# The low parts of the weights made by DVE alone, without POOL's quarter

**Profiler page.** One profiled execution on the slowest core, in us unless ns is written; L12 is line 12 of the kernel. 1 busy time (PEld: TensorE's weight loads), 2 busy tenths in 40 slices (PEclk: granted clock), 3 DMA queues, 4 the chain that ended last, 5 costly groups with the idle time before them and its releaser, 6 DMA issues.

```text
span 903.0 us, 6902 instructions; the slowest of 8 cores (895.7 to 903.0 us)
## 1 busy us (share of the span) xinstructions
PE 673.5 (75%) x2350; PEld 499.9 (55%) x2350; DVE 688.4 (76%) x461; ACT 550.8 (61%) x426; POOL 731.2 (81%) x287
## 2 busy tenths in 40 slices
PE   2464999996877578958776687776787798876783
PEld 1343887874654456636554465554565575554562
DVE  4869759698699879869557866667866799765995
ACT  5553445568588466659455775555765676665782
POOL 4898646487799879949889988889888999995795
PEclk9576788887999776868677877777777788887896
DMA  8998669999699988979899999999999999999971
GB/s 280 276 346 279 224 217 303 331 323 325 236 300 353 342 295 270 326 272 307 268 302 317 306 300 307 294 314 313 312 301 299 310 331 348 339 336 337 343 229 23
DMA packets 41289, 267.18 MB, mean 296 GB/s; under 512 B 6812, under 2 KB 7324, under 8 KB 9320
## 3 DMA queue, kind: packets, MB, share of 16 engines
q1 hardware_dynamic: 41176, 266.63, 90.1%
q10 hardware_dynamic: 80, 0.13, 0.1%
HBM read 266.22 MB, written 0.52 MB: 295 GB/s over the span
## 4 chain that ended last, share of the span: by engine, by line
POOL 41%; PE 21%; DVE 18%; ACT 9%; DMA 6%; issue 4%; SPq 0%; DVEq 0%; ACTq 0%
POOL w_lo L422 38%; PE bank L1116 13%; DVE w_lo L712 9%; ACT w_hi L495 8%; DMA raw<-weights 6%; PE bank L1110 5%; PE bank L1112 2%; POOL rest_sq L434 1%; POOL w_lo L418 1%; DVE ya_t L920 1%; DVE mix L926 1%; PE bank L1155 1%; DVE h L968 1%; DVE rest_g L722 0%; DVE yb_t L924 0%
## 5 line engine op out<-in xcount | busy, mean ns | idle before, releaser
L422 POOL TENSOR_TENSOR w_lo<-raw,w_hi 128x512 fp32r<-128x512 f32 x247 | 682.3, 2789 | 132.8 <-ACT w_hi L495 132.6
L712 DVE TENSOR_TENSOR w_lo<-raw,w_hi 128x1536 fp32r<-128x1536 f32 x247 | 525.5, 2159 | 89.5 <-ACT w_hi L495 89.0
L495 ACT CAST w_hi<-raw 128x2048 fp32r<-128x2048 f32 x247 | 460.6, 1903 | 85.6 <-PE bank L1110 34.0
L1116 PE MATMUL bank<-w_lo,h_s 128*128 128x512 f32 x416 | 146.1, 478 | 86.9 <-POOL w_lo L422 82.8
L1116 PEld LDWEIGHTS bank<-w_lo,h_s 128*128 128x128 f32 x416 | 92.5, 236 | 131.6 <-issue 114.7
L515 ACT COPY shift<-bank 64x512 f32<-64x512 f32 x58 | 33.7, 583 | 210.6 <-PE bank L1116 209.3
L1116 PE MATMUL bank<-w_hi,h_s 128*128 128x512 f32 x416 | 138.5, 459 | 1.2 <-issue 1.2
L1116 PEld LDWEIGHTS bank<-w_hi,h_s 128*128 128x128 f32 x416 | 94.7, 231 | 23.5 <-issue 1.9
L1116 PE MATMUL bank<-w_lo,own_s 128*128 128x512 f32 x192 | 65.3, 470 | 41.7 <-POOL w_lo L422 33.9
L1116 PE MATMUL bank<-w_hi,own_s 128*128 128x512 f32 x192 | 64.8, 469 | 26.0 <-ACT w_hi L495 26.0
L1116 PEld LDWEIGHTS bank<-w_lo,own_s 128*128 128x128 f32 x192 | 41.5, 229 | 62.0 <-issue 45.2
(11 more groups left out here) (184 smaller groups left out, 552.0 us busy)
## 6 DMA issues: line engine op xcount, KB each, us to landing
raw<-weights SPq DMA_DIRECT2D x247, 1024.0 KB, 10.0
raw<-weights SPq DMA_DIRECT2D x12, 256.0 KB, 8.4
raw<-x_win SPq DMA_DIRECT2D x1, 1024.0 KB, 13.6
raw<-x_rest SPq DMA_DIRECT2D x1, 1024.0 KB, 18.5
raw<-x_own SPq DMA_DIRECT2D x1, 512.0 KB, 5.1
h<-x_tok SPq DMA_DIRECT2D x1, 512.0 KB, 12.6
rope_kt<-rope_k SPq DMA_DIRECT2D x1, 256.0 KB
bias<-rpb SPq DMA_DIRECT2D x16, 16.0 KB
```

Source lines behind the costliest of these rows:

```text
L422: nc.gpsimd.tensor_tensor(w_lo[:, slot, DVE_COLS:], raw[:, slot, DVE_COLS:], w_hi[:, part, DVE_COLS:].bitcast(F32), ALU.subtract).then_inc ...
L495: nc.scalar.copy(w_hi[:, n % SPLIT], raw[:, slot]).then_inc(hi_ready, 1)
L712: nc.vector.tensor_tensor(w_lo[:, slot, 0:DVE_COLS], raw[:, slot, 0:DVE_COLS], w_hi[:, part, 0:DVE_COLS].bitcast(F32), ALU.subtract).then_ ...
L1116: ins = nc.tensor.matmul(bank[:, acc_bank(a)], stationary[NAMES[u]][:, k].rearrange("p s t -> p (s t)"), moving, start=begins, stop=ends)
```

**Old kernel.**

- time, median of 3 runs: 902.95 us (901.44 to 903.09)
- profiled execution, slowest core: span 903.0 us (cores 895.7 to 903.0)
- PE busy: 673.5 us (75%)
- DVE busy: 688.4 us (76%)
- ACT busy: 550.8 us (61%)
- POOL busy: 731.2 us (81%)
- DMA: 267.18 MB, mean 296 GB/s

**Task.**

```python
xn = rmsnorm(h, g_pre_mix)
proj = xn @ w_in                       # qa ka va qb kb vb gate_a gate_b
ya = neighbourhood_attention(qa, ka, va, rpb) @ w_branch_a
yb = gqa_attention(axial_rope(rmsnorm(qb)), axial_rope(rmsnorm(kb)), vb) @ w_branch_b
mix = (sigmoid(gate_a) * ya + sigmoid(gate_b) * yb) @ w_out
h = h + rmsnorm(mix, g_post_mix)
g, u = split(rmsnorm(h, g_pre_ffn) @ w_ffn_in)     # d_ff 5632
h = h + rmsnorm((silu(g) * u) @ w_ffn_out, g_post_ffn)
h = h + rmsnorm(sigmoid(h @ w_ple_gate) * (p_l @ w_ple), g_ple)
```

**Change tried.** DVE subtracts all 2048 columns of each chunk in one instruction, and all 512 columns of each piece in the last three chunks. POOL makes no low parts any more, its two semaphores are gone, and TensorE waits for DVE alone. POOL keeps its small tasks: the folds of the squares, the roots, the bias mask and one block of the output. The casts of ACT, the loads and the matmuls are as they were. Cut to its core:

```diff
-DVE_COLS = 1536
+DVE_COLS = SUBS * N
...
-TAIL_DVE = 352
+TAIL_DVE = N
...
-            def split_to(c):
-                while split_next[0] <= min(c, CHUNKS - 1):
-                    n = split_next[0]
-                    slot, part = slot_of("w", n), n % SPLIT
...
-                    pool.wait_ge(hi_ready, n + 1)
-                    nc.gpsimd.tensor_tensor(w_lo[:, slot, DVE_COLS:], raw[:, slot, DVE_COLS:],
-                                            w_hi[:, part, DVE_COLS:].bitcast(F32), ALU.subtract).then_inc(lo_pool, 1)
...
-            split_to(CHUNKS - 1)
             root(EMB)
...
                             pe.wait_ge(tail_dve, tail_tile(n, i) + 1)
-                            pe.wait_ge(tail_pool, tail_tile(n, i) + 1)
...
                     pe.wait_ge(lo_dve, n + 1)
-                    pe.wait_ge(lo_pool, n + 1)
                     products(n, 1).then_inc(chunk_used, 1)
```

More of the change, by code:

```diff
@@ L290, in build @@
         tail_landed = [sem(f"tail_landed{i}") for i in range(TAIL * SUBS)]
-        tail_high, tail_dve, tail_pool = sem("tail_high"), sem("tail_dve"), sem("tail_pool")
-        hi_ready, lo_dve, lo_pool, chunk_used = sem("hi_ready"), sem("lo_dve"), sem("lo_pool"), sem("chunk_used")
+        tail_high, tail_dve = sem("tail_high"), sem("tail_dve")
+        hi_ready, lo_dve, chunk_used = sem("hi_ready"), sem("lo_dve"), sem("chunk_used")
         shifted, acc_read = sem("shifted"), sem("acc_read")
@@ L406, in _ @@
             nc.gpsimd.memset(minus_half[:], -0.5).then_inc(consts_set, 1)
-            split_next = [0]
-            def split_to(c):
-                while split_next[0] <= min(c, CHUNKS - 1):
-                    n = split_next[0]
-                    slot, part = slot_of("w", n), n % SPLIT
[L413 to L420, removed]
-                    pool.wait_ge(hi_ready, n + 1)
-                    nc.gpsimd.tensor_tensor(w_lo[:, slot, DVE_COLS:], raw[:, slot, DVE_COLS:],
-                                            w_hi[:, part, DVE_COLS:].bitcast(F32), ALU.subtract).then_inc(lo_pool, 1)
             def fold_rows(n):
@@ L438, in _ @@
             fold_rows(OWN_X)
-            split_to(2)
             fold_rows(WIN_X)
-            split_to(4)
             fold_rows(REST_X)
-            split_to(ENDS[first("qb") + 1] + AHEAD)
             pool.wait_ge(consts_set, 2)
@@ L451, in _ @@
                                     ALU.add).then_inc(bias_masked, 1)
-            split_to(ENDS[first("qb") + 1] + 1 + AHEAD)
             pool.wait_ge(qb_var_set, 1)
             nc.gpsimd.tensor_tensor(qb_rstd[0:OWN], qb_var[0:OWN], minus_half[0:OWN], ALU.pow).then_inc(qb_root, 1)
-            split_to(ENDS[first("kv")] + 1 + AHEAD)
             pool.wait_ge(kb_var_set, 1)
@@ L463, in root @@
                                         minus_half[0:OWN, 0:1], ALU.pow).then_inc(root_ready, 1)
-            split_to(ENDS[first("out") + FB - 1])
             root(MIX)
-            split_to(ENDS[first("out") + FB - 1] + 3)
             root(PRE_FFN)
-            split_to(ENDS[first("ffn_out") + FB - 1])
             root(FFN)
-            split_to(CHUNKS - 1)
             root(EMB)
```

**Effect.** Run time went down by 7.5%.

The changed kernel took 834.62 us (median; 832.75 to 836.07) against 903.02 us for the kernel before (with a fourth run beside the three in the table): a ratio of 0.925, with a 95% interval of 0.923 to 0.927. That is 68 us less, and the time lies inside the predicted range of 832 to 888 us, near its lower end.

A forecast was written before the change was run, and what follows sets the result against it. The prediction took POOL to pace the kernel before and the weight stream to bound it after: 814 us of stream plus about 20 us at the end and about 20 us between 100 and 150 us gives 854 us, range 832 to 888 us.

The forecast's parts named there:

- Step 1: Long stretches of ordinary chunks: POOL's 512-column subtraction, 2789 ns mean, sets the pace, 38% of the span; TensorE idles for it.
- Step 2: DVE's subtraction per chunk: growing from 1536 to 2048 columns, its shortest time of 1.76 us scales to 2.35 us.
- Step 3: DVE's total: 580 us of subtractions plus 163 us of unchanged other work, about 743 us, need not set the pace.
- Step 4: Weight stream: it takes over the pace, needing 814 us for the same bytes at the same rate.
- Step 5: Whole kernel: 814 us of stream plus about 20 us and about 20 us gives 854 us, nearly 5% less.
- The two allowances of 20 us: Time added to the stream's 814 us: about 20 us at the end, about 20 us between 100 and 150 us.
- The one for the end: End of the kernel: about 20 us added because the last slices move next to nothing.
- The one for the stretch from 100 to 150 us: Between 100 and 150 us: about 20 us added because TensorE is full and the stream drops to 220 GB/s.
- The rival for a slower kernel: DVE, in order: at 2.88 us its work is 874 us, waits for ACT's shift delay splits, about 925 us; slower 0.07.

**Why the prediction was right, and where it was off.**

**The main cause.** POOL's subtraction and DVE's subtraction, each reading two tensors from SBUF, did not run side by side but took turns. POOL's instruction of 512 columns takes 1.27 us when nothing is in its way and took 2.79 us at the mean; DVE's of 1536 columns takes 1.74 us and took 2.16 us. In turns a chunk cost at least 1.27 + 1.74 = 3.01 us; DVE alone does all 2048 columns in 2.29 us. The 3.01 us alone would still fit into the 3.34 us that a chunk takes after the change (834.6 us over 250 chunks). It was 3.6 us before because the turns were uneven: POOL's instruction took up to 8.7 us, and other work of DVE was held too. How these add up to 3.6 us was not worked out. The number that shows it: with DVE making everything and POOL doing a useless subtraction of 512 columns per chunk that TensorE waits for, the kernel took 982.6 us; with two POOL fills in its place, which read nothing, last 1.05 us together and are waited for just the same, it took 834.4 us, the time of the changed kernel (834.6 us). With the useless subtraction and nobody waiting for it, the kernel took 902.7 us, as before the change. With that load gone, the weight stream sets the pace: its queue went from 90.1% to 95.9% of the span.

The Trainium skill, page "SBUF — State Buffer", section "SBUF: two separate sides", describes this as a port pair shared by VectorE and GpSimd, "an exclusive lock, not a bandwidth split", which a VectorE instruction with two SBUF inputs contends for only against a GpSimd one that reads SBUF. The runs agree: the reading instruction had a mean of 2.97 us (1.04 us at its shortest), the writing one never took over 0.54 us, and DVE sums with one input in PSUM took the same time before and after (682 and 676 ns). That it is the reading, and nothing else in which a fill differs from a subtraction, no run here shows by itself.

**Step 1, POOL paces the kernel and TensorE waits for it: right, with half of the reason missing.** The prediction read the mean of 2.79 us as POOL's own pace, while it counted DVE's excess over its shortest instruction as POOL's disturbance. The disturbance went both ways. Had 2.79 us been POOL's own speed, POOL's work without anyone waiting for it should have cost nothing; it cost all of the 68 us (902.7 us), by estimate some 42 us through DVE and 26 us through one wait for a root behind POOL's backlog. In that same run, while DVE stood still, POOL did 25 of these subtractions at 1.24 us each. A second result that is merely late, 2.6 us after the high part and held by nobody, took 857.4 us, so that lateness alone is worth about 23 us.

**Step 2, DVE's instruction grows to 2.35 us: right.** It measured 2.29 us at the mean, with a median of 2.29 us. Taking the shortest instruction as the undisturbed one was what kept the estimate from the mean's 2.88 us.

**Step 3, DVE's other work stays at 163 us, 743 us in all: too high.** It fell to 688.7 - 560.6 = 128 us. DVE's other instructions with two inputs in SBUF had been held by POOL as well: a gate product of 64x512 went from 1765 to 676 ns. DVE took over a third more columns per chunk and was busy as long as before, 688 us. (The 743 us over 250 chunks are 2.97 us, not 2.98.)

**Step 4, the stream takes over: right.** ACT's waits for the weights rose from 27 to 136 us, and the stream's share of the chain that ended last from 6% to 40%. With DVE relieved of a further 128 us, by leaving out a quarter of the low parts, the kernel took 821.6 us: 13 us for 128, so DVE is not what limits it, though it still contributes.

**Step 5, the sum of 814 + 20 + 20 = 854 us: 19 us too high.** This is the term that was mis-sized, or rather two of its three parts. (854 us is also 5.4% less than 903 us, not "nearly 5%".) The queue's busy time was taken over as 0.901 x 903 = 814 us, and it came to 0.959 x 834.3 = 800 us for the same 266.63 MB: the rate while busy rose from 328 to 333 GB/s. The two allowances of 20 us together were 34 us (834.3 - 800). The one for the end was right: from 800 us on the DMA engines were busy 45% of the time, which leaves 19 us. The one for the stretch from 100 to 150 us was not: with the engines busy 94% of it, it leaves 3 us. The other 12 us lie at the start and scattered.

That TensorE held the stream back in this stretch, as the prediction had it, is borne out: it was busy 49.0 of the 50 us before and 49.5 after, and ACT waited for it for 27 us before and 23 us after. What the prediction left out is that TensorE would be faster there. Its granted clock in the stretch went from 0.81 to 1.00 of 2.4 GHz, one product from 433 to 389 ns, and the stream from 244 to 306 GB/s. One of the three groups of 80 products on `win_s`, the input rows of the attention window, before and after (shortest, median and longest in ns, first and last start in us):

```profile
L1110 PE MATMUL bank<-w_hi,win_s x80: 432/433/435, 96.4 to 171.8; 128*128 128x512 f32 x80
...
L1082 PE MATMUL bank<-w_hi,win_s x80: 389/389/397, 88.3 to 153.1; 128*128 128x512 f32 x80
```

**The rival for a slower kernel,** with DVE's instruction at 2.88 us and its waits for ACT adding up to 925 us, did not come: without POOL there was nobody to stretch it, and DVE's longest subtraction was 2.75 us.

**The granted clock is not the main cause, but it has a share.** It rose with the change, from a mean of 0.79 to 0.93 of 2.4 GHz, and in the stretch from 400 to 700 us from 0.74 to 1.00, the full 2.4 GHz. It looks like a rival, but with POOL subtracting unwaited for, the kernel ran at about 0.89 and took 902.7 us, while the kernel with POOL's share halved ran at about 0.82 and took 876.1 us. The order of the times is not the order of the clocks. The cores of one execution say the same. In the profiled one of the kernel before, from 400 to 700 us, two cores had a clock of 0.88 and 0.89 and moved 302 and 305 GB/s, two had 0.78 and moved 304 and 306 GB/s, and four had 0.74 or 0.75 and moved 300 or 301 GB/s; in the changed kernel all eight moved 337 to 339 GB/s. Where TensorE is full, the clock does count: the 240 products on `win_s` at 389 instead of 433 ns are 11 of the 68 us. Why the clock was higher there after the change is not shown, and what it adds elsewhere was not isolated.

**What to carry to other kernels.**

An engine's mean duration says how long it was occupied, not how much work it has: look at the shortest of the same form first, and where the shortest is half of the median, ask what holds it. Giving VectorE's two-input work partly to GpSimd does not add a second engine here, it adds turns; of the work tried for GpSimd beside a busy VectorE only the short fills, which read nothing from SBUF, were free. That nobody waits for it is not enough: the useless subtraction then still cost 68 us, through VectorE and through one small task that stood behind it in GpSimd's queue. And when the engine that paced a kernel is removed, the floor is what the next one needs at its undisturbed rate, which can be a little better than the rate seen under the old one.

**What the runs showed that was not expected.**

- The turns are not even. A POOL subtraction of 1.03 us took up to 16.1 us when nobody waited for it, while DVE's longest in the same run was 4.5 us. From 499 us on, five of POOL's took 35.8 us, and three of DVE's in a row 6.7 us, which is their undisturbed length: POOL was passed over for several DVE instructions.
- A useless GpSimd instruction that no engine waits for can cost as much as the useful one did: 902.7 us against 904.2 us for the kernel before in the same comparison.
- The stream moved 337 to 339 GB/s on each of the eight cores from 400 to 700 us in the changed kernel. The Trainium skill, page "HBM Reference", section "Specifications (TRN2)", states about 358 GB/s per core when both cores of a pair stream; the rates here stay 5% to 6% below it.
- A share of 12.5% of the columns still cost 42 us over the changed kernel (876.1 against 834.6 us).
